# Mixture-of-experts routing in four batches, with overflow slots placed later

### What does this kernel compute?

```python
ALPHA = 2 ** 0.25
x1 = layer_norm(ALPHA * x + mixer(x), ln1_g, ln1_b)         # 1032 rows of 1024
scores = sigmoid(x1 @ w_router)                              # 16 experts in 4 groups
sel = scores + b_router
gidx = argmax(top_k(sel.reshape(-1, 4, 4), 2)[0].sum(-1))    # the best group of a row
eidx = top_k(where(in_group(gidx), sel, -1e30), 2)[1]        # two experts in it
gw = take(scores, eidx); gw = gw / gw.sum(-1, keepdims=True)
for e in range(16):                                          # each expert: 1024 -> 256 -> 1024
    h = silu(x1 @ w1[e]) * (x1 @ w3[e])
    out += gate[:, e] * (h @ w2[e])
y = layer_norm(ALPHA * x1 + out, ln2_g, ln2_b)
```

### What does the change do?

Routing runs in batches of 4, 2, 2 and 1 tiles. TensorE forms the positions of the second batch between the two halves of the last tile's projection, and VectorE places that batch right after choosing it. Steps of `choose` and `place` that do not depend on each other are interleaved, and some of the gate steps move from `choose` to `place`. The number of overflow tiles of an expert is found by one comparison with eight thresholds and a sum. The first two weight splits of VectorE come after the last slots, and the overflow slots after the rows and the weights of the first tiles.

```diff
--- before.py
+++ after.py
@@ -264,7 +264,7 @@
         prod = at(BI + 256 + 8 * CH, [P, CH])
 
         WORDER = RORDER
-        BATCHES = ((0, 4), (4, 6), (6, 9))
+        BATCHES = ((0, 4), (4, 6), (6, 8), (8, 9))
         DX = D + 4
 
         wo_raw = [at(OT + OB, [P, KD, 512]), at(XT, [P, KD, 512])]
@@ -279,7 +279,7 @@
 
         def part_bank(s):
 
-            return 7 if s < NT - 1 else 6
+            return 6 if s in (6, 7) else 7
 
         acc = at(RING, [P, NT + 1, DX])
         xin = at(OT + 3 * OB, [P, 2, D])
@@ -644,7 +644,9 @@
                 r = rows(WORDER[s])
                 pe.wait_ge(S("x1T"), s + 1)
                 if s == BATCHES[2][0]:
-                    pe.wait_ge(S("score"), 2)
+                    pe.wait_ge(S("near"), 1)
+                elif s == BATCHES[3][0]:
+                    pe.wait_ge(S("near"), 2)
                 for k in range(KD):
                     g = k % 4
                     m = mm(ps[32 * g:32 * g + 32, part_bank(s), 384:384 + r], wr[:, k, :], x1T[:, k, 0:r],
@@ -656,8 +658,6 @@
                 pe.wait_ge(S("lgT"), N("lgT", s + 1))
                 if s == 0:
                     pe.wait_ge(S("sel16"), N("sel16", 1))
-                if s == BATCHES[2][0]:
-                    pe.wait_ge(S("near"), 1)
                 mm(ps[0:r, 6 + batch_of(s) % 2, s * NE:(s + 1) * NE], lgT[:, 0:r], sel16[:], start=True, stop=True
                    ).then_inc(S("lg"), 1)
 
@@ -684,19 +684,21 @@
                 if s == 7:
                     pe.wait_ge(S("rc"), 112)
                     positions(0)
+                if s == 8:
+                    positions(1)
                 y_half(s, 1)
                 if s == 2:
                     part_logits(0)
                 else:
                     logits(s - 2)
                 x1_transposes(s - 1)
-            positions(1)
             part_logits(NT - 1)
             logits(NT - 1)
             x1_transposes(NT)
             part_logits(NT)
             logits(NT)
             positions(2)
+            positions(3)
 
             def x_transposes(q):
                 u = q % 2
@@ -902,11 +904,12 @@
                          ).then_inc(S("w2h"), 1)
 
             evict_logits(NT - 1)
+            scores(2)
             w13_high(0)
-            w13_high(1)
             evict_x1T(NT)
             evict_logits(NT)
-            scores(2)
+            scores(3)
+            w13_high(1)
             w13_high(2)
             rows_high(0)
             rows_high(1)
@@ -1201,53 +1204,54 @@
                                   .to_broadcast([P, 4 * n, 4]), ALU.mult).then_inc(S("mask"), 1)
                 dve.wait_ge(S("mask"), b + 1)
 
-                link(dve.tensor_tensor(R["tmp"][:, sl], R["chosen"][:, sl], per_expert(R["first"][:], n), ALU.mult))
-                link(dve.tensor_reduce(R["top"][:, sl], R["tmp"][:, sl], AX.X, ALU.max))
-                link(dve.tensor_tensor(R["oh0"][:, sl], R["tmp"][:, sl], per_token(R["top"][:, sl], n), ALU.is_equal))
-                link(dve.tensor_tensor(R["oh1"][:, sl], R["chosen"][:, sl], R["oh0"][:, sl], ALU.subtract))
-
+                dve.tensor_tensor(R["tmp"][:, sl], R["chosen"][:, sl], per_expert(R["first"][:], n), ALU.mult)
                 link(dve.tensor_tensor(R["gate"][:, sl], R["s"][:, sl], R["chosen"][:, sl], ALU.mult))
+                dve.tensor_reduce(R["top"][:, sl], R["tmp"][:, sl], AX.X, ALU.max)
                 link(dve.tensor_reduce(R["gsum"][:, sl], R["gate"][:, sl], AX.X, ALU.add))
+                dve.tensor_tensor(R["oh0"][:, sl], R["tmp"][:, sl], per_token(R["top"][:, sl], n), ALU.is_equal)
+                link(dve.tensor_scalar(R["grec"][:, sl], R["gsum"][:, sl], 1e-30, ALPHA, ALU.max, ALU.mult))
+                dve.tensor_tensor(R["oh1"][:, sl], R["chosen"][:, sl], R["oh0"][:, sl], ALU.subtract)
+                dve.reciprocal(R["grec"][:, sl], R["grec"][:, sl])
                 link(dve.tensor_tensor(R["gate"][:, sl], R["gate"][:, sl], R["oh0"][:, sl], ALU.mult))
-                link(dve.tensor_reduce(R["g0"][:, sl], R["gate"][:, sl], AX.X, ALU.add))
-                link(dve.tensor_scalar(R["grec"][:, sl], R["gsum"][:, sl], 1e-30, ALPHA, ALU.max, ALU.mult))
-                link(dve.reciprocal(R["grec"][:, sl], R["grec"][:, sl]))
-                link(dve.tensor_tensor(R["gsum"][:, sl], R["gsum"][:, sl], R["g0"][:, sl], ALU.subtract))
-                link(dve.tensor_tensor(R["g0"][:, sl], R["g0"][:, sl], R["gsum"][:, sl], ALU.subtract))
-                dve.tensor_tensor(acc[:, sl, D], R["g0"][:, sl], R["grec"][:, sl], ALU.mult)
-                dve.tensor_tensor(acc[:, sl, D + 1], R["gsum"][:, sl], R["grec"][:, sl], ALU.mult)
-                link(dve.tensor_copy(acc[:, sl, D + 2], R["top"][:, sl]))
 
             def place(b):
                 s0, s1 = BATCHES[b]
                 n, sl = s1 - s0, slice(s0, s1)
+                link(dve.tensor_reduce(R["g0"][:, sl], R["gate"][:, sl], AX.X, ALU.add))
                 dve.wait_ge(S("pos"), b + 1)
                 inside = ps[:, 6 + b % 2, 144:144 + NE * n].rearrange("p (t e) -> p t e", e=NE)
                 total = ps[:, 6 + b % 2, 256:256 + NE * n].rearrange("p (t e) -> p t e", e=NE)
+                dve.tensor_tensor(R["gsum"][:, sl], R["gsum"][:, sl], R["g0"][:, sl], ALU.subtract)
                 for j in range(n):
                     link(dve.tensor_tensor(R["pre"][:, s0 + j + 1, :], R["pre"][:, s0 + j, :], total[:, j, :], ALU.add))
+                dve.tensor_tensor(R["g0"][:, sl], R["g0"][:, sl], R["gsum"][:, sl], ALU.subtract)
                 link(dve.tensor_tensor(R["rank"][:, sl], inside, R["pre"][:, sl], ALU.add))
                 dve.tensor_scalar(R["over"][:, sl], R["rank"][:, sl], P - 0.5, None, ALU.is_gt)
+                dve.tensor_tensor(acc[:, sl, D], R["g0"][:, sl], R["grec"][:, sl], ALU.mult)
                 link(dve.tensor_tensor(R["near"][:, sl], R["rank"][:, sl], per_expert(R["base"][:], n), ALU.add))
+                dve.tensor_tensor(acc[:, sl, D + 1], R["gsum"][:, sl], R["grec"][:, sl], ALU.mult)
                 link(dve.scalar_tensor_tensor(R["tmp"][:, sl], R["over"][:, sl], 1e6, R["near"][:, sl], ALU.mult, ALU.add))
-                pick(R["tmp"], R["slotS"], sl)
+                dve.tensor_copy(acc[:, sl, D + 2], R["top"][:, sl])
+                sums(sl)
+                link(dve.tensor_copy(R["slotS"][:, sl, :].rearrange("p t c -> p c t"), R["slotf"][:, :, sl]))
                 dve.sem_inc(S("near"), 1)
 
-            def pick(v, to, sl):
-
-                dve.tensor_tensor(R["far"][:, sl], R["oh0"][:, sl], v[:, sl], ALU.mult)
-                link(dve.tensor_tensor(R["tmp2"][:, sl], R["oh1"][:, sl], v[:, sl], ALU.mult))
+            def sums(sl):
+
+                dve.tensor_tensor(R["far"][:, sl], R["oh0"][:, sl], R["tmp"][:, sl], ALU.mult)
+                link(dve.tensor_tensor(R["tmp2"][:, sl], R["oh1"][:, sl], R["tmp"][:, sl], ALU.mult))
                 dve.tensor_reduce(R["slotf"][:, 0, sl], R["far"][:, sl], AX.X, ALU.add)
                 link(dve.tensor_reduce(R["slotf"][:, 1, sl], R["tmp2"][:, sl], AX.X, ALU.add))
-                link(dve.tensor_copy(to[:, sl, :].rearrange("p t c -> p c t"), R["slotf"][:, :, sl]))
 
             def overflow():
 
                 ne = R["pre"][:, NT + 1, :]
-                link(dve.tensor_scalar(R["nt"][:], ne, P + 0.5, None, ALU.is_gt))
-                for m in range(2, 9):
-                    link(dve.scalar_tensor_tensor(R["nt"][:], ne, m * P + 0.5, R["nt"][:], ALU.is_gt, ALU.add))
-                link(dve.tensor_copy(R["inc"][:, 0, :], R["nt"][:]))
+                full = cmp16[:].rearrange("p (x e) n -> p x e n", x=2)[:, 0].rearrange("p e n -> p (e n)").rearrange("p (e m) -> p e m", m=8)
+                link(dve.tensor_scalar(R["so"][:], ne, 1.0 / P, -(P + 0.5) / P, ALU.mult, ALU.add))
+                link(dve.tensor_tensor(full, R["so"][:].rearrange("p (e o) -> p e o", o=1).to_broadcast([P, NE, 8]),
+                                       R["tileno"][:, 0:8].rearrange("p (o m) -> p o m", o=1).to_broadcast([P, NE, 8]), ALU.is_gt))
+                dve.tensor_reduce(R["nt"][:], full, AX.X, ALU.add)
+                link(dve.tensor_reduce(R["inc"][:, 0, :], full, AX.X, ALU.add))
                 cur = 0
                 for d in (1, 2, 4, 8):
                     dve.tensor_copy(R["inc"][:, 1 - cur, 0:d], R["inc"][:, cur, 0:d])
@@ -1265,14 +1269,11 @@
             def far_slots():
                 inc = R["inc"][:, 0, :]
                 link(dve.tensor_tensor(R["so"][:], inc, R["nt"][:], ALU.subtract))
-                link(dve.tensor_scalar(R["so"][:], R["so"][:], float(P), float(NE * P - P), ALU.mult, ALU.add))
+                link(dve.tensor_scalar(R["so"][:], R["so"][:], float(P), float(NE * P - P) - 1e6, ALU.mult, ALU.add))
                 link(dve.tensor_tensor(R["tmp"][:], R["rank"][:], per_expert(R["so"][:], NT + 1), ALU.add))
```

(18 more changed lines are left out.)

### Where does the old version spend its time?

The page is one execution under the profiler, slowest core; times in us unless marked ns, Lnnn a source line. Parts: engine busy times, 40 slices in busy tenths (PEclk is TensorE's granted clock), DMA queues, the critical chain, the costliest instruction groups (busy, mean ns, idle before and its releaser), DMA issues.

```text
span 1432.6 us, 20170 instructions
## 1 busy us (share of the span) xinstructions
PE 1316.1 (92%) x7828; PEld 1092.8 (76%) x7828; DVE 861.8 (60%) x1391; ACT 555.6 (39%) x860; POOL 225.9 (16%) x211
## 2 busy tenths in 40 slices
PE   6999999999999999999999999999828999999960
PEld 4774566876569999989888999877726878888850
DVE  3531255333556777757333344566776989999956
ACT  3310166231751111111111111212316879888857
POOL 0200000004311222231121000000254111222220
PEclk9999999999999999999999999999958999999985
DMA  7222200002026666555465513312578999998745
GB/s 237 72 81 90 71 1 24 25 12 89 1 72 219 192 195 206 169 159 207 147 225 183 176 68 117 134 60 89 184 290 299 384 317 326 321 328 265 240 137 236
DMA packets 75251, 238.11 MB, mean 166 GB/s; under 512 B 17061, under 2 KB 27508, under 8 KB 61454
## 3 DMA queue, kind: packets, MB, share of 16 engines
q1 hardware_dynamic: 48598, 160.80, 31.5%
q0 software_dynamic: 17856, 59.20, 14.0%
q10 hardware_dynamic: 8704, 16.84, 3.3%
HBM read 213.55 MB, written 65.74 MB: 195 GB/s over the span
## 4 chain that ended last, share of the span: by engine, by line
PE 68%; DMA 20%; DVE 4%; issue 3%; ACT 3%; POOL 0%; SPq 0%; POOLq 0%; DVEq 0%; ACTq 0%
DMA tmp_yd<-b,b 19%; PE ps L512 13%; PE ps L514 13%; PE ps L513 13%; PE ps L1549 6%; PE ps L1543 3%; PE ps L1519 3%; PE ps L1544 3%; PE ps L1545 3%; PE ps L1662 3%; PE ps L1702 2%; PE ps L554 1%; ACT b L942 1%; DMA b<-in_xT 1%; ACT b L938 1%
## 5 line engine op out<-in xcount | busy, mean ns | idle before, releaser
L512 PE MATMUL ps<-b,b 128*128 128x344 f32 (+2 forms) x1488 | 526.4, 354 | 3.9 <-issue 1.9
L514 PE MATMUL ps<-b,b 128*128 128x344 f32 (+2 forms) x1488 | 516.1, 347 | 0.1
L513 PE MATMUL ps<-b,b 128*128 128x344 f32 (+2 forms) x1488 | 516.0, 347 | 0.0
L512 PEld LDWEIGHTS ps<-b,b 128*128 128x128 f32 (+1 forms) x1488 | 279.8, 188 | 38.2 <-issue 12.5
L514 PEld LDWEIGHTS ps<-b,b 128*128 128x128 f32 (+1 forms) x1488 | 279.4, 188 | 24.7
L513 PEld LDWEIGHTS ps<-b,b 128*128 128x128 f32 (+1 forms) x1488 | 279.8, 188 | 21.4 <-issue 0.2
L789 ACT ACTIVATE b<-ps,b 128x344 f32<-128x344 f32 x96 | 52.7, 549 | 393.2 <-PE ps L514 393.1
L1291 DVE TENSOR_TENSOR b<-b,b 128x2048 fp32r<-128x2048 f32 x64 | 146.6, 2291 | 19.9 <-ACT b L859 11.7
L1519 PE MATMUL ps<-b,b 128*128 128x128 f32 (+1 forms) x782 | 115.6, 281 | 36.2 <-DMA b<-tmp_xs 18.3
L1080 DVE TENSOR_TENSOR b<-b,ps 128x344 f32<-128x344 f32 x72 | 36.9, 512 | 179.6 <-PE ps L514 173.2
L1519 PEld LDWEIGHTS ps<-b,b 128*128 128x128 f32 (+1 forms) x782 | 91.8, 144 | 64.2 <-DMA b<-tmp_xs 18.5
(11 more groups left out here) (289 smaller groups left out, 1499.0 us busy)
## 6 DMA issues: line engine op xcount, KB each, us to landing
b<-in_w SPq DMA_DIRECT2D x96, 1024.0 KB
b<-in_w_merge SPq DMA_DIRECT2D x32, 640.5 KB, 4.7
tmp_xs<-b ACTq DMA_DIRECT2D x32, 514.0 KB
b<-tmp_xs SPq DMA_DIRECT2D x32, 514.0 KB
b<-in_w_in SPq DMA_DIRECT2D x8, 1024.0 KB, 7.5
b<-in_xT SPq DMA_DIRECT2D x4, 1024.0 KB, 11.9
b<-in_w_out SPq DMA_DIRECT2D x4, 1024.0 KB, 7.6
b<-in_x SPq DMA_DIRECT2D x8, 512.0 KB, 4.0
```

What stands on the lines that cost most here:

```text
L512: mm(out, hi, mhi, start=start, stop=False)
L513: mm(out, hi, mlo, start=False, stop=False)
L514: return mm(out, lo, mhi, start=False, stop=stop)
```

### How long did it take before?

| what | value |
|---|---|
| time, median of 3 runs | 1433.75 us (1432.77 to 1435.81) |
| time of the profiled execution | 1434.37 us |
| its span in the profile | 1432.6 us |
| TensorE busy | 1316.1 us, 92% |
| VectorE busy | 861.8 us, 60% |
| ScalarE busy | 555.6 us, 39% |
| GpSimd busy | 225.9 us, 16% |
| granted TensorE clock, mean | 0.967 |

### Faster or slower?

Change in run time: +0.88%.

The kernel after takes 1447.01 us (median of 4 runs, 1446.03 to 1450.67) against 1434.3 us of the kernel before: 12.7 us more, a ratio of 1.0088 (95% interval 1.0073 to 1.0103). Its profiled execution took 1446.76 us, with a span of 1444.9 us.

The account below looks back on a forecast made before the run. It took the handover from routing to experts, where TensorE stands still 18.32 us, as where the change acts. Earlier rows -1.5, stall +6.5 and about 1 us catching up gave +6 us: 1439.8 us, range 1433 to 1446.

Parts of the forecast that it names:

- the slots be ready 11 us behind the first transposes: Overflow slots, moved after the row splits and one weight split, were estimated ready at 1077 instead of 1063.
- the 18 scatters take 22.5 us: On GpSimd, the overflow scatters were to take 22.5 us and land near 1102 to 1106.
- TensorE stall for 4 to 9 us: The second down-weight split, waiting for the overflow scatters, would end at 1104 to 1108, stalling its matmuls; 6.5 us summed.
- its 1.5 us for earlier rows: Where routing hands over to the experts, first gathered rows come 1 to 2 us earlier, entered as -1.5.
- its 1 us for what follows the stall: After the TensorE stall, about 1 us was added for catching up.
- the 1.27 us for a step: Spacing of successive scatters, about 1.27 us, read as 17 steps from 1063.32 to 1084.82.
- the 5 us for four of them: Four of the six scatters go ahead of the last tile's routing, worth 5 us.
- the 1100.5 us that were wanted: The time by which the second down-weight split should end; forecast to end at 1104 to 1108 with its 2.3 us.
- the wait for the mask of tiles 4 and 5: Before the last tile's second half, TensorE waits from 1024.72 until the mask is written at 1027.12: 2.4 us.

### Why the time rose, and where the prediction fell short

The prediction was 1439.8 us, with a range of 1433 to 1446 us; the kernel after took 1447.0 us. The direction and the mechanism were right, the size was not.

**The main cause.** The change computes the overflow slots on VectorE only after the first rows are split. The 18 scatters that use them then start 17 us later (1080.67 against 1063.32 us), the last one starts 17 us later too (1107.67 against 1090.42 us), and the split of the second expert's down weights, which overwrites what they read, waits 12.0 us for the last one to land; TensorE stands still for 10.2 us. With only these slots and the third weight split moved behind the row splits, the kernel before took 1447.3 us, the whole loss. With four instead of 18 such scatters in both kernels the wait disappeared and the difference shrank from 12.7 to 2.7 us. In the kernel after the chain of work that ended last runs through the scatters, this split and TensorE; in the kernel before it runs through GpSimd's additions to the output rows, which take 71% of its time from 1060 us on.

**The stall was mis-sized, because the series of scatters was read too short.** The prediction let the slots be ready 11 us behind the first transposes (measured 10.4 us), the 18 scatters take 22.5 us as in the kernel before, and TensorE stall for 4 to 9 us, 6.5 us in the sum. The step that failed is the length of the series. It was read from the kernel before up to a scatter that starts at 1084.82 us, which was taken for the last. It is the fifteenth; three more follow, and the last starts at 1090.42 and ends at 1091.39 us. So the 18 scatters take 28.1 us in the kernel before, and 28.0 us in the kernel after: the change moved the series and did not lengthen it. With 5.6 us more, the prediction's own steps give a landing at 1108 to 1112 us (the split began at 1110.86 us) and a stall of about 9 to 13 us where 10.2 us were measured; with its 1.5 us for earlier rows and its 1 us for what follows the stall that makes about 1445 us. There was little slack to begin with: in the kernel before, the split began 7.4 us after the last scatter had been issued.

Two smaller slips did not carry the error. From the first scatter to the fifteenth there are 14 steps and not 17, so the 1.27 us for a step came out right by luck: undisturbed scatters are 1.28 us apart, and the 5 us for four of them stand. And 1104 to 1108 us against the 1100.5 us that were wanted make a stall of 3.5 to 7.5 us, not 4 to 9 us.

**Scatters beside weight splits are longer, but that is not where the time went.** Four of the 18 scatters took 2.12, 1.89, 2.81 and 2.32 us in the kernel after, each beginning while a VectorE weight split of 2.29 us ran; the others took about 0.97 us. In the kernel before there were four as well (2.24, 2.45, 1.90 and 2.75 us). When the first two weight splits were placed behind the overflow slots, the last two scatters to first slots went from 2.43 and 1.90 us to 0.97 us each; seven of the 18 overflow scatters then ran beside a split, and from the first to the last 30.9 us passed. The Trainium skill says on the page "SBUF — State Buffer", section "Who interferes with whom", that a VectorE instruction with two inputs in SBUF contends with a GpSimd instruction that reads SBUF. The split has two such inputs and the scatter reads its indices there; the trace agrees, with 0.97 us against 1.9 to 2.8 us.

**The clock after the stall was not in the sum.** After 10.2 us without work TensorE had a granted clock of 0.55 for 4.5 us, and the 12 matmuls took 4.71 us instead of 2.86 us: 1.85 us more. The prediction had 1 us for what follows the stall. About 1.5 us came back later: the end of these 12 matmuls was 13.3 us later than in the kernel before (1118.25 against 1104.98 us), the end of TensorE's work 11.75 us later.

**The earlier first rows were nearly lost.** The prediction gave them 1 to 2 us, and the profile 0.7 us, measured from the logits ahead of the wait for the mask (42.6 against 43.3 us). Even that is not sure: in the kernel before with late overflow slots 42.7 us passed there, and with four overflow scatters 42.5 us. From the last normalized row to the first transposes the time fell by 2.9 us (29.9 to 27.1 us): four scatters went ahead, but the last two ran beside the first weight splits. Of that the wait for the mask of tiles 4 and 5 took back 2.2 us; it was 2.69 us long where 2.4 us were forecast.

This wait can cost more than its length. In the profiled execution of the kernel after, the granted clock behind it was 1.00, and the last half tile of the projection took 5.6 us. With the splits and the overflow slots put back where they had been, the clock was 0.65 behind the same wait of 2.69 us, the half tile took 8.4 us, and the kernel 1440.3 us although the long stall was gone. From the logits ahead of the wait to the transposes of the last normalized rows 18.7 us passed there, 15.6 us in the kernel after and 13.5 us in the kernel before. So the four batches did not pay for themselves there either: the kernel was still 7.0 us slower than before, and its trace shows 5.2 us of that in this stretch.

**Undoing one part was not enough.** With the overflow slots alone put back ahead of the first rows, the kernel took 1442.0 us and not the 1433 to 1436 us that I expected: the scatters started 9 us sooner but still behind the first transposes, and the split began 10.1 us after the last one was issued, instead of 3.2 us, so that TensorE still stood for 7.0 us. Behind the wait for the mask the granted clock was 0.80 there, which put the first transposes 1.9 us further behind the logits (44.5 against 42.6 us). To start late is sufficient for the loss; to start 9 us sooner did not undo it.

**What stays open.** In the profiled execution 2.3 us of the 12.3 us lie ahead of everything that the change touches (the logits at the same point start at 1012.96 against 1010.68 us); the granted clock falls there at other moments of the first 400 us. With the overflow slots moved late in the kernel before, the same point came at 1010.71 us and the loss was as large. Runs of the kernel before spread from 1430 to 1438 us. Whether those 2.3 us belong to the change, and how the 2.7 us that remained with few scatters divide between them and the wait for the mask, was not settled. Nor was a second path by which late scatters can cost time: the additions to the output rows stand behind the scatters on GpSimd, and the first of them started 9.5 us later. In the kernel after the second addition waited for TensorE's result, so the stall came last; whether the time would be regained if the split alone did not have to wait, no run shows, since with four scatters both delays are gone. That the last scatters landed late when they were issued beside weight loads is seen in the traces, but the loads were never moved by themselves.

### What carries over to other kernels?

Before work is moved behind "the urgent part", list who waits for its last consumer: here it was a buffer that a later weight split overwrites, 7.4 us behind the issue of the last scatter in the kernel before, and the move used up more than that. Follow a series to its last member before its length goes into a sum: 18 scatters were taken to end with the fifteenth, and the missing 5.6 us were most of the error. When a series of GpSimd scatters shifts, count anew which VectorE operations run beside it, since a scatter that began while a two-input split ran was 0.9 to 2 us longer. A wait put in front of TensorE's last tile should be priced with the lower clock that may follow it, not by its length alone.

### What did the runs show of the hardware?

- A scatter of 128 rows occupies GpSimd for 0.97 us, and 1.28 us pass from one to the next. A scatter that begins while a VectorE subtraction of two 128x2048 operands in SBUF runs takes 1.9 to 2.9 us; one in whose last 0.3 to 0.7 us such a subtraction began stayed at 0.97 us.
- The same wait of TensorE of 2.69 us, after the same work, was followed by a granted clock of 1.00 in the kernel after, of 0.65 with both moves undone, of 0.80 with the overflow slots alone put back, and of 0.77 with four overflow scatters.
- The split that waits for the last overflow scatter began 3.2 us after that scatter's issue with little else on the DMA queues (in two kernels), and 6.0, 7.9 and 10.1 us after it where two weight loads of 1 MB were issued 0.8 to 4 us before or after it.
